# Mix, output projection and second norm as one stage by slabs, with x1 in DRAM

### Which function is being tuned?

```
h  = rmsnorm(x, norm_mix)
qa,ka,va,za,ba,aa, qb,kb,vb,rb,lrb, gate_a,gate_b = split(h @ w_in)      # 1024 x 7192
o_a = gated delta rule(conv(qa,ka,va), ...) ; o_b = gated linear attention(qb,kb,vb, ...)
y_a = (rmsnorm(o_a) * silu(za)) @ w_a_out                                # 512 -> 1024
y_b = (rmsnorm(o_b) * silu(rb)) @ w_b_out                                # 1024 -> 1024
x1  = x + (sigmoid(gate_a) * y_a + sigmoid(gate_b) * y_b) @ w_o
h2  = rmsnorm(x1, norm_ffn)
u, g = split(h2 @ w_ffn_in)                                              # 2 x 2816
y   = rmsnorm(x1 + (gelu(causal_dwconv3(u)) * g) @ w_ffn_out, norm_final)
```

### What was edited?

**First norm.** The barrier behind the constants goes. SP issues x at once, into six buffers; 14 of the constants' loads are issued by ACT, the identity by SP behind two x tiles. POOL issues the three q, k, v weight loads at the start. ACT takes square sums of three tiles, then their roots together; `hb` has three buffers, and four PSUM banks are used.

**Linear attention.** POOL issues `wa` ahead of decode row 8 and `wga` ahead of row 15, `wb` and `wgb` behind the last row. The stage end with its barriers goes: mix follows in each engine's list.

**One stage.** The mix goes by slabs, features innermost. In the first slab all `wa`/`wga` products come first (kept in `m1s`), then all `wb`/`wgb`; from the second slab on, a unit's four products go to banks 0 to 3. Mix of the first slab goes to `mix0`, that of slab s into slab s-1 of `obT`. Rows are cut into 20 tiles of 104. While slab s is mixed, the four tiles of slab s-1 are projected (banks 4, 5), added to x in one of five buffers `xr`, stored to `x1d` in DRAM, normed, transposed (banks 6, 7) and evicted by ACT into `hT`. `wo` is loaded behind the first slab. The FFN's convolution weights and rows come in one set of 22 transposes in the first slab.

**FFN.** It reads `hT`. The last slab of the first two blocks comes behind their first four; the transposes of tiles 18 and 19 lie between. `x1` is loaded from `x1d` behind the last store. No barrier stands before the FFN.

The diff, cut to its core:

```diff
+    x1d = nc.dram_tensor("x1d", [NT, D], F32, kind="Internal").ap()
-        def sp_consts():
+        def act_load_consts():
+            for k in cnames[1:]:
+                act.dma_start(out=cn[k][:, :], in_=I[k][:, :]).then_inc(ld_c, 16)
...
+        NX = 6
+        def sp_norm1():
+            for ti in range(18):
+                if ti == 2:
+                    sp.dma_start(out=ident_f[:, :], in_=I["c_ident"][:, :]).then_inc(ld_id, 16)
+                    sp.dma_start(out=nw_bc[:, :], in_=I["norm_mix"][0:1, :].partition_broadcast(128)).then_inc(ld_nw, 16)
+                if ti >= NX:
+                    sp.wait_ge(d_hb, ti - NX + 1)
+                sp.dma_start(out=xst[ti % NX][0:TILES[ti][1], :], in_=tile_src(ti)).then_inc(x_in[ti % NX], 16)
...
+        def act_norm1():
+            for g in range(6):
+                for ti in range(3 * g, 3 * g + 3):
+                    af(jk[0:n, ti % 2, :], xst[ti % NX][0:n, :], AF.Square, accum_out=nst[0:n, ti, 0:1])
...
+                af(nst[:, gs, 1:2], nst[:, gs, 0:1], AF.Ln, scale=1.0 / D, bias=eps_col[:, 0:1]).then_inc(a_ln, 1)
+                af(nst[:, gs, 2:3], nst[:, gs, 1:2], AF.Exp, scale=-0.5).then_inc(a_rs, 1)
+                if g:
+                    ev_norm1(3 * g - 1)
...
@@ pool_gla
+                if b == 8:
+                    pool.wait_ge(f_p, fill_no[("g", 19)] + 1)
+                    pool.dma_start(out=wa[:, :, :], ...).then_inc(ld_wa, 16)
+                if b == 15:
+                    pool.wait_ge(f_p, fill_no[("v", 16, 1)] + 1)
+                    pool.dma_start(out=wga[:, :, :], in_=w_in_blk(GA, 1024)).then_inc(ld_wga, 16)
...
-        stage_end()
+        out_at = {(t // 4 + 1, t % 4 + 1): t for t in range(16)}
+        tr_at = {(t // 4 + 1 + (t % 4 + 6) // 8, (t % 4 + 6) % 8): t for t in range(16)}
+        def pool_mix_load():
+            pool.wait_ge(b_kv, 34)
+            pool.wait_ge(b_ot, 17)
+            pool.wait_ge(b_Sbb, 17)
+            pool.dma_start(out=wb[:, :, :], ...).then_inc(ld_wb, 16)
+            pool.wait_ge(b_qs, 16)
+            pool.dma_start(out=wgb[:, :, :], in_=w_in_blk(GB, 1024)).then_inc(ld_wgb, 16)
+        def pool_mix():
+            for v in range(40):
+                s, oc = v // 8, v % 8
+                if v == 8:
+                    pool.wait_ge(m_g, 8)
+                    pool.dma_start(out=wo[:, :, :], ...).then_inc(ld_o, 16)
+                m1 = m1s[:, oc, :] if s == 0 else sA[v % 2][:, :]
+                pool.wait_ge(m_da, v + 1)
+                pool.wait_ge(m_db, v + 1)
+                pool.tensor_tensor(out=mix_of(s, oc, 0, 416), in0=m1, in1=sB[v % 2][:, :], op=ALU.add).then_inc(m_g, 1)
+        def sp_mix():
...
+            for t in range(NTS):
+                sp.wait_ge(o_d, 2 * t + 2)
+                sp.dma_start(out=x1d[TS * t:TS * t + TS, :], in_=xr[t % 5][0:TS, :]).then_inc(st_x[t % 5], 16)
+                if t + 5 < NTS:
+                    sp.wait_ge(n_hb, t + 1)
+                    sp.wait_ge(st_x[t % 5], 16 * (t // 5 + 1))
+                    x_load(t + 5)
+        def pe_unit(v):
+            s, oc = v // 8, v % 8
...
+                pe.wait_ge(m_da, v)
+            pe_group(0, wa, oaT, 4, oc, s)
+            pe.wait_ge(m_sa, v)
+            pe_group(1, wga, hT, 8, oc, s).then_inc(m_qa, 1)
+            pe.wait_ge(m_db, v)
+            pe_group(2, wb, obT, 8, oc, s)
+            pe.wait_ge(m_sb, v)
+            pe_group(3, wgb, hT, 8, oc, s).then_inc(m_qb, 1)
+        def pe_mix():
+            pe_slab0()
+            for v in range(8, 40):
+                pe_unit(v)
+                at_ = (v // 8, v % 8)
+                if at_ in tr_at:
+                    pe_ntr(tr_at[at_])
+                if at_ in out_at:
+                    pe_outp(out_at[at_])
+            pe_ntr(14)
+            pe_outp(16)
+            pe_ntr(15)
+            pe_outp(17)
+            pe_outp(18)
+            pe_ntr(16)
+            pe_outp(19)
+            pe_ntr(17)
+        def act_mix():
...
+            for v in range(8, 40):
+                act.wait_ge(m_g, v - 1)
+                act_sig(sA[v % 2][:, :], 1, m_qa, v, m_sa)
+                act_sig(sB[v % 2][:, :], 3, m_qb, v, m_sb)
+                at_ = (v // 8, v % 8)
+                if at_ in out_at:
+                    t = out_at[at_]
+                    act_sumsq(t)
+                    if t % 4 == 3:
+                        act_roots(t - 3, t + 1)
+                if at_ in tr_at:
+                    act_ev(tr_at[at_])
...
@@ groups of the FFN
+                    if it[0] == "u" and it[1] < 2 and s == 4:
+                        continue
...
+                if it == ("u", 1):
+                    add_group(("p", 0), ("u", 0), 4, f_pre, 5)
+                    add_group(("p", 0), ("u", 1), 4, f_pre, 10)
@@ pool_ffn
+            pool.wait_ge(m_qb, 40)
+            pool.wait_ge(m_g, 40)
@@ pe_ffn
+                if i == 2:
+                    pe_ntr(18)
+                if i == 4:
+                    pe_ntr(19)
@@ dve_ffn, add_x1
+                if it == ("d", 0, FFN_GROUPS[0][1], 0) and ti == 0:
+                    dve.wait_ge(ld_x, 16 * 18)
@@ sp_ffn
+            for i in range(5):
+                sp.wait_ge(st_x[i], 64)
+            for ti in range(18):
+                c0, n = TILES[ti]
+                sp.dma_start(out=x1[0:n, ti, :], in_=x1d[c0:c0 + n, :]).then_inc(ld_x, 16)
```

More of the change, by code:

```diff
@@ L206, in dve_consts @@
             dve.wait_ge(p_wca, 1)
[L207 to L214, removed]
-        sb.top = m_top
[L218 to L291, removed]
@@ L337, in build @@
         wsl = alloc_wsl()
+        m_norm = sb.top
         m_work, sb.top = sb.top, m_lr
@@ L350, in build, with pool_w_qkv @@
         wplan = plan_jobs([1, 1, 1, 1])
+        def pool_w_qkv():
+            for g in range(3):
+                pool.dma_start(out=wsl[wplan[g][0]][:, :, :], in_=w_in_blk(g * 512, 512)).then_inc(wld[wplan[g][0]], 16)
+        sb.top = m_norm
+        NX = 6
+        nw_bc = sb("nw_bc", [128, D], F32)
+        xst = [sb("xst%d" % i, [128, D], F32) for i in range(NX)]
+        hb = [sb("hb%d" % i, [128, D], BF16) for i in range(3)]
+        jk = sb("jk", [128, 2, D], BF16)
+        nst = sb("nst", [128, 18, 4], F32)
@@ new lines, in n_ev, with ev_norm1 @@
+        def n_ev(ti, of_act):
+            return sum(1 for t in range(ti + 1) if (t % 3 == 2) == of_act)
+        def ev_norm1(ti):
+            c0, n = TILES[ti]
+            src = pbf(ti % 4).rearrange("p (k c) -> p k c", k=8)[:, :, 0:n]
+            if ti % 3 == 2:
+                act.wait_ge(p_tr, ti + 1)
+                af(hT[:, :, c0:c0 + n], src, AF.Copy).then_inc(a_ev, 1)
+            else:
+                dve.wait_ge(p_tr, ti + 1)
+                dve.tensor_copy(out=hT[:, :, c0:c0 + n], in_=src).then_inc(d_ev, 1)
@@ L351, in build @@
+        sp_norm1()
+        pool_consts()
+        pool_w_qkv()
+        act_load_consts()
+        act_norm1()
+        dve_norm1()
+        pe_norm1()
+        pe_consts()
+        act_consts()
+        dve_consts()
+        nc.all_engine_barrier()
+        sb.top = m_top
         ld_sdc, st_out = sem("ld_sdc"), sem("st_out")
@@ L375, in pool_qkv @@
             pool.memset(bg_all[:, :, :].rearrange("p a b -> p (a b)"), 0.0).then_inc(g_set, 1)
-            for g in range(3):
-                pool.dma_start(out=wsl[wplan[g][0]][:, :, :], in_=w_in_blk(g * 512, 512)).then_inc(wld[wplan[g][0]], 16)
             for cc in range(12):
@@ new lines, in build @@
+        sb.top = m_lr
+        mix0 = sb("mix0", [128, 8, 416], BF16)
+        sA = [sb("sA%d" % i, [128, 416], F32) for i in range(2)]
+        assert sb.top <= m_top - 8192
+        sb.top = m_top + 16384
+        wo = sb("wo", [128, 8, 1024], BF16)
+        sb.top = m_top + 16384
+        m1s = sb("m1s", [128, 8, 416], F32)
+        sb.top = m_xm
+        sB = [sb("sB%d" % i, [128, 416], F32) for i in range(2)]
+        m_xr = sb.top
+        xr = [sb("xr%d" % i, [128, D], F32) for i in range(5)]
@@ new lines, in pe_outp @@
+        def pe_outp(t):
+            s, j = t // 4, t % 4
+            if t == 0:
+                pe.wait_ge(ld_o, 16)
+                pe.wait_ge(f_dw, 2)
+            if j == 0:
+                pe.wait_ge(m_g, 8 * (s + 1))
+            for half in range(2):
+                if t:
+                    pe.wait_ge(o_d, 2 * t - 1 + half)
+                for kc in range(8):
+                    i = mm(PB[4 + half][0:TS, 0:512], mix_of(s, kc, TS * j, TS), wo[:, kc, half * 512:(half + 1) * 512], kc == 0, kc == 7)
+                i.then_inc(o_p, 1)
@@ L1919, in build @@
         dve_mix()
[L1920 to L1923 removed]
+        sb.top = m_hT + 33280
         x1 = sb("x1", [128, 18, D], F32)
[L1925 to L1936 removed]
@@ L2135, in evict_u @@
                     act.wait_ge(f_set, 1)
+                    for i in range(2 * fc):
+                        act.wait_ge(st_x[i], 64)
                 else:
```

464 lines of the change are left out of this document (292 added, 172 removed).

### Where does the old version spend its time?

How to read it: one execution, slowest core, us unless ns; L and a number is a source line. 1 busy time by engine, 2 the same in 40 slices (tenths; PEclk the granted TensorE clock), 3 DMA queues, 4 the chain that set the end, 5 groups by cost and what they waited for, 6 DMA issues and landing times. The chain is left out here.

```text
span 2063.3 us, 29632 instructions; the slowest of 8 cores (2031.5 to 2063.3 us)
## 1 busy us (share of the span) xinstructions
PE 1621.5 (79%) x9411; PEld 914.0 (44%) x9448; DVE 1044.3 (51%) x1800; ACT 850.5 (41%) x1977; POOL 336.8 (16%) x293
## 2 busy tenths in 40 slices
PE   1387746887888769888887299975737999999998
PEld 1233323555555525555554055532333555454553
DVE  2267764565565525555645022212433766576668
ACT  4478824554555426666655022210252213032135
POOL 0011112333333310212121022210001010000000
PEclk9999967886888859889988599987857999999999
DMA  3510012002000061211110900015005142231414
GB/s 118 126 18 1 1 20 37 21 23 42 22 22 22 27 105 29 61 42 62 42 62 31 143 1 1 1 46 161 11 12 72 21 62 31 32 46 16 56 20 165
DMA packets 89713, 94.38 MB, mean 46 GB/s; under 512 B 5774, under 2 KB 77198, under 8 KB 89478
## 3 DMA queue, kind: packets, MB, share of 16 engines
q0 software_dynamic: 44768, 37.28, 13.1%
q1 hardware_dynamic: 44796, 55.21, 8.5%
HBM read 107.23 MB, written 22.52 MB: 63 GB/s over the span
## 5 line engine op out<-in xcount | busy, mean ns | idle before, releaser
L115 PE MATMUL pb<-h2T,wsl 128*128 128x416 bf16 x1760 | 312.6, 341 | 14.0 <-DMA wsl<-w_ffn_in 14.0
L115 PEld LDWEIGHTS pb<-h2T,wsl 128*128 128x128 bf16 x1760 | 172.7, 98 | 153.7 <-issue 18.2
L124 DVE TENSOR_TENSOR x<-x,pb 128x512 f32<-128x512 f32 (+1 forms) x180 | 123.0, 686 | 136.7 <-PE pb L115 90.8
L121 ACT ACTIVATE preF<-pb 128x416 f32<-128x416 f32 x110 | 57.2, 520 | 319.8 <-PE pb L115 319.8
L115 PE MATMUL pb<-wsl,aT 128*128 128x512 bf16 (+1 forms) x777 | 172.4, 380 | 1.4 <-issue 1.0
L124 DVE TENSOR_TENSOR sg<-pb,sg 128x416 f32<-128x416 f32 x80 | 47.4, 592 | 198.3 <-ACT sg L121 198.3
L115 PEld LDWEIGHTS pb<-wsl,aT 128*128 128x128 bf16 (+1 forms) x792 | 75.5, 97 | 97.8 <-issue 8.6
L115 PE MATMUL pb<-hT,wsl 128*128 128x416 bf16 x480 | 99.3, 370 | 17.5 <-ACT pre L121 13.0
L121 ACT ACTIVATE sg<-pb 128x416 f32<-128x416 f32 x80 | 41.4, 517 | 173.1 <-PE pb L115 173.0
L124 DVE TENSOR_TENSOR aT<-gu,pb 128x416 bf16<-128x416 bf16 x110 | 62.6, 587 | 94.0 <-PE pb L115 54.9
L132 DVE SCALAR_TENSOR_TENSOR cvf<-preF,wcfT,cvf 128x2064 f32<-128x2064 f32 x44 | 104.2, 2368 | 4.9 <-DVE cvf L132 0.5
(11 more groups left out here) (296 smaller groups left out, 3196.3 us busy)
## 6 DMA issues: line engine op xcount, KB each, us to landing
wsl<-w_ffn_in POOLq DMA_DIRECT2D x22, 512.0 KB, 7.6
xst<-xp SPq DMA_DIRECT2D x16, 512.0 KB, 3.2
Sg<-sg SPq DMA_DIRECT2D x16, 512.0 KB, 4.3
ng_s<-Sgn SPq DMA_DIRECT2D x16, 512.0 KB, 3.1
x<-xp SPq DMA_DIRECT2D x16, 512.0 KB, 22.3
y_p<-preF SPq DMA_DIRECT2D x16, 512.0 KB, 2.7
wsl<-w_ffn_out POOLq DMA_DIRECT2D x6, 768.0 KB, 8.1
Sd<-sd SPq DMA_DIRECT2D x16, 256.0 KB, 3.4
```

Of the source, the lines that this page charges most:

```text
L115: return pe.matmul(out, lhsT=lhsT, rhs=rhs, start=first, stop=last)
L121: return act.activation(out=out, in_=in_, func=func, **kw)
L124: return dve.tensor_tensor(out=out, in0=in0, in1=in1, op=op)
```

### How fast was the old version?

| what | us |
|---|---|
| median of 3 runs (lowest, highest) | 2059.73 (2058.91, 2063.93) |
| the profiled execution | 2064.78 |
| its span, slowest core (core 0) | 2063.3 |
| spans of the 8 cores | 2031.5 to 2063.3 |
| busy in the span: TensorE, DVE, ACT, POOL | 1621.5, 1044.3, 850.5, 336.8 |

### What was predicted before the run?

TensorE's work bounds the mix and FFN, its waits for weights and norm chains the stretches around them. Norm -26.4, new stage -130.8 and FFN -1.4 sum to -158.6; from the median 2059.73 that gives 1901 us, range 1884 to 1930.

### What happened to the run time?

Faster: a run takes 7.0% less time than it did.

The change makes the kernel faster: 1916.1 us, 0.930 of the time before (95% interval 0.928 to 0.932). Some executions of any of these kernels are some per cent slower, with the cores of a die at a lower granted clock, so every total here is the median of the others, and only the profile of the run with roots after each tile is of a slower one. The profiled execution took 1916.02 (span 1914.5, slowest core 2). A time is that of the slowest of eight cores, and which core that is changes between executions; so stages are compared by the mean of the cores, each read from its own timeline of TensorE: from the start to the projection's first matmul, on to the last matmul of the linear attention, on to the first matmul of the feed-forward network (FFN), on to the end.

What follows compares the result with a forecast made beforehand.

Steps and rivals of the forecast that it cites:

- the step that failed: First norm: transfers put x in at 52 us and the projection's start at 71.1, a gain of 26.4 us.
- a norm over 75 us: First norm: listed among the signs that would show the forecast wrong; the projection was expected to start near 71 us.
- ACT's fourteen issues: First norm: 14 DMA issues of 0.33 us each, 4.6 us, costed at nothing because no x tile has landed.
- transfers set more of it: First norm and wo's load: norm at today's pace, +9, and wo at 31.9, +16, giving 1926 us; chance 0.18.
- not early: Linear attention: POOL reaches the loads late, wga and wgb are waited for, some 20 us, giving 1921; chance 0.03.
- the tile at the lower clock: New stage: first output-projection tile after the wait for wo takes 5.91 against 2 x 1.73 us, costing 2.5.
- single banks: Mix units: one PSUM bank per product instead of two costs 0, as products are read out before banks are wanted.
- roots 4 x 1.9: New stage: ACT's table loads for four tiles' roots delay DVE's product 1.9 us, four times, 7.6 in all.
- tail: End of the new stage: TensorE waits 2.4 us for tile 14's normed row; projections fill the rest.
- wo's wait from below: New stage: lower estimate of TensorE's wait for wo, 4.0 us with an 11.4 us landing, against 8.8 forecast.
- the B product's slack: Mix units: the B product is read out 0.58 us before its PSUM bank is wanted again, so no wait.
- the rival of dearer table loads: New stage: ACT must empty first, so eight loads take 2 x 1.28 us each, +10, giving 1911; chance 0.03.
- the slower rival: New stage: short waits in every unit keep TensorE at 1.2 GHz, +262 us, ending at 2163; chance 0.03.

Runs made afterwards that it cites:

- wo early: Changed kernel with the first slab's scratch laid over x tiles 2 to 4, so POOL issues wo behind the linear attention's last gate; 1907.1 us, 0.925.
- roots moved: Changed kernel with a slab's first three tiles' second-norm roots taken behind its third tile, the fourth's two units later; 1913.7 us, 0.928.

### Why was the prediction right, and where it missed?

The direction and the place of the gain were right; the time came 15 us above the forecast of 1901. Slowest core against slowest core: norm 97.48 to 81.13, -16.4 where -26.4 was forecast; stage 433.2 to 298.6, -134.6 for -130.8; FFN -1.6 for -1.4; the middle +3.7 for 0. That is 9.8 short; the other 5 lie in the point of departure, since the sum was made against the profiled execution (2064.78) and set against the median (2059.73), while the new profile stands at its own median.

**First norm: the step that failed.** "So x 25.1, three weights (3.15 MB) 20.7, constants and norm row (some 1.1 MB at x's rate) 3.4: 49.2, from about 3 us on, so x is in at 52." The mechanism was right, the term was too small: x with the norm row took 28.9, the weights 24.6, the constants 3.0, 56.5 in all, and the last x tile, issued at 55.99, was in 5.7 us later, at 61.7. From there to the barrier (71.5) it took 9.8, where the prediction had 9.3, and the stretch behind the barrier was right too. The prediction's own sign of being wrong, "a norm over 75 us", came true.

ACT's fourteen issues were mis-sized as well (11.2 us, not 4.6). Costing them at nothing was right, as taking them away moved nothing, but the reason given, that no x tile has landed by then, was not: the first tile landed 2.3 us after its issue at 1.07, and with ACT free two tiles were squared by 6.7. What covered the issues was the third tile, waited for until 14.12 even so. That cover was luck.

The rival "transfers set more of it" had the norm's start at 80 and held the better half of the truth there; its other half, wo at 31.9, did not happen (landing 14.0). In sum, 1916 lies nearer to that rival's 1926 than to 1901.

**Early loads: right, on a smaller margin.** No wait for the four weights. But wga, wb and wgb took 20.0, 22.4 and 37.1 us to land, where the forecast had some 16 for the first two; wgb, issued at 1096.0, was in at 1133.1, some 4 us ahead of its use. With all four issued behind the last gate, 30 us are lost; the rival "not early", for two of them, had some 20.

**The stage: right within 4 us, and nearly wait by wait.** First slab 1.2 for 1.0; wo 7.6 for 8.8; the tile at the lower clock behind it 5.33 - 3.46 = 1.9 for 2.5; single banks 0; roots 4 x 1.9, as forecast; tail 2.4 + 0.4. Three runs bear out single prices: wo early -11.0, roots moved -6.8, a wait put into each unit +53.8 for 51. Two of the prediction's side figures do not come out of their own terms, and the sum uses neither: wo's wait from below is 2.75 + 11.4 - 9.84 = 4.3, not 4.0, and the B product's slack is 12 x 0.176 - 1.59 = 0.52, not 0.58.

**Table loads.** The ACTIVATE begins 1268.14 - 1266.84 = 1.30 after the load's start, and the load 0.07 after the step ahead of it: 1.3 us per switch. The Trainium skill, page "ScalarE: Activation LUTs", section "What ACT_TABLE_LOAD costs", counts 2.66 per switch with its drain; this trace does not agree, and the rival of dearer table loads fell.

**The clock.** The stage was granted 0.96 to 1.00, so the slower rival fell too. Short waits put in on purpose cost a fifth more than they last (64.6 for 53.8), at a mean of 0.95 that falls to 0.50 seven times. The Trainium skill, page "TensorE: Matmul & The Clock Gate", section "A second HAM failure mode: psum-queue depth-cycling", tells of a kernel whose cycling through PSUM banks, with small pauses between groups, swung the clock between its levels. The stage as predicted does not show that; the run with a wait in each unit does, at a small part of the rival's price.

**The middle: open.** The prediction costed it at nothing; it took +4.0 in the mean. The stage ahead of the linear attention alone took 501.3 for 494.1, so the rest gave some 3 back. On core 0 the granted clock from 316 to 356 us was 0.75 and 0.66 (by 20 us), where before it was 0.92 and 0.83 at the same distance from that stage's barrier (332.8 to 372.8). But that is not the whole of it: in the second profile of the kernel before, core 2 had the same 0.75 and 0.66 there (337.1 to 377.1), and no core of that profile took over 496.9. Constants issued on ACT go with the longer stage in the changed kernel's variants, but did not lengthen it in the kernel before. What does, no run settled.

**FFN and x1.** The reload of x1 stayed hidden: no engine waits for it, and the FFN took 498.4 for 499.1.

### What carries over to other kernels?

A weight that is loaded early is free only where it does not lie in front of data that the start waits for: count all transfers of a start together, and issue late what is used late. Ahead of a barrier, look at what POOL still has in flight. A wait is priced with the cover of the place where it stands: the same two table loads cost 1.9 us at one place and nothing at another, and moving them took 6.8 us off the stage though there were then twice as many.

### What did the runs show of the hardware?

- POOL's drain at a barrier lasted until its DMAs had landed: 24.8 us, until 68.1, with the last weight in at 68.0, while all engines' work was over at 55.7. SP's drain at the same barrier took 0.13 us, from 42.3 on, with an x tile in flight until 46.1.
- A DMA issue on ACT's queue took 0.42 us at first and up to 2.02 while the DMA engines were busy; fourteen took 11.2 us. In the kernel before with its constants on ACT, with nothing else in flight, an issue took 0.36 to 0.58 us, and fifteen took 7.2.
- wa, half the size of the other weights of the mix, took 11.4 us from its issue inside the linear attention, 10.4 when issued late, and 10.2 in the kernel before; wga, issued right behind the late wa, landed 13.6 after it.
- With a short wait in each unit, TensorE's granted clock was 1.00 most of the time and fell to 0.50 seven times in 235 us, 12 us of full-speed time in all.
